# A two-layer hybrid transformer on one core: low parts of layer 0's mixing weights on GpSimd, and eight modulation chunks ahead of the projections

## The chip, the core and the metric

The kernel runs on one core of a Trainium2 chip. The metric is the time of one execution on the device in microseconds; the kernel before took 2669.51 us in the median of three runs (2668.06 to 2669.59).

## What is computed

Two layers run over 256 latent and 256 context tokens of width 1024, all in fp32. Each layer has a mixing sub-layer (attention and a convolution branch side by side) and a channel sub-layer (dense SwiGLU in layer 0, top-2-of-8 experts in layer 1). Both are modulated: a vector `mod = silu(c) @ w_ada[l] + b_ada[l]` of 6 x 1024 numbers gives shift, scale and gate of either sub-layer. The mixing sub-layer, cut to what matters here:

```
sh1, sc1, gt1, sh2, sc2, gt2 = split(silu(c) @ w_ada[l] + b_ada[l], 6)
h = rmsnorm(x, g_mix[l]) * (1 + sc1) + sh1
p = h @ w_in[l]                                   # q, k, v, conv a and g, gates
attn = attention(rope(rmsnorm(q)), rope(rmsnorm(k)), v)
z = depthwise_conv31(a * sigmoid(g)) + db
conv = silu(layernorm(z)) @ w_conv_o[l]
x = x + gt1 * ((sigmoid(ga) * (attn @ w_attn_o[l]) + sigmoid(gc) * conv) @ w_out[l])
```

## The kernel before

**Products in three parts.** A product of fp32 numbers is made of three matmuls over rounded parts: high x high, high x low, low x high. So each weight chunk (1024 KB, 128 x 2048 elements) passes four engines: SyncE (SP) loads it into one of two slots of `raw`; ScalarE (ACT) copies it to `w_hi` (`split` at L483 ff., the copy is L488), which rounds it; VectorE (DVE) subtracts, `w_lo = raw - w_hi` (`split`, L803); TensorE (PE) multiplies (L1307). The semaphores `raw_loaded`, `hi_done`, `lo_done` and `mm_done` count chunks. ACT may overwrite a `w_hi` slot once the chunk two back is multiplied; SP may overwrite a `raw` slot once its low part is made. Two slots mean that the parts of a chunk are made while PE is busy with the chunk ahead of it.

**Phases.** `PHASES` lists the weight matrices in the order of the program. In layer 0: `ag_a` (first half of the convolution input), `q`, `kv`, `ag_b` (second half), then the attention proper, `attn_o`, `ga`, `gc` (gates), `conv_o`, `w_out`, `ffn_up`, `ffn_down`. A pair of chunks is one turn of a loop that every engine runs for itself, `phase(...)`; on DVE a turn is: low part of the odd chunk, evacuation of the even one, other work, low part of the next even chunk, evacuation of the odd one, other work. Each engine does its instructions in the order in which they are written.

**DVE's other work.** The depthwise convolution is 31 taps per channel block (L963, L966), spread over the phases as `between`: 24 taps in a turn of `q`, 32 in `kv`, two with each unit of the attention, 26 in a turn of `attn_o` or `ga`. Between them stand the sums for the head norms (L919), the head norms and rotary (L925 to L944) in `ag_b`, and behind `ga` the sum over channels of the convolution (L1096), which PE spreads to all partitions (L1370) after the first pair of `gc`.

**Modulation.** `w_ada` of a layer is 24 chunks of 256 columns. A chunk is loaded, multiplied by PE with the two condition vectors (`ada`, L1386), copied to a row by ACT (`ada_copy`, L525), turned to columns by PE (`ada_turn`, L1394), and added to the bias by DVE (`ada_add`, L843) into `mods`. Of layer 0, eleven chunks (`ADA_FIRST`) run ahead of the projections through four slots; the other 13 run beside phases (`ADA_PHASES`), one per turn of a loop, with one slot `ada_raw`. The first norm (L877 on) waits for all eleven. Ahead of the projections the order on SP is: conditions, two modulation chunks, the constants, two chunks, x (two halves), five chunks, the first two weight chunks, two chunks. POOL only fills constants (L472 to L475).

## Time and profile before

| | us |
|---|---|
| median of three runs | 2669.51 |
| the profiled execution | 2670.67 |
| its span, first to last instruction | 2668.9 |
| PE busy | 2429.7 (91%) |
| DVE busy | 1838.4 (69%) |
| ACT busy | 1399.6 (52%) |
| POOL busy | 0.7 (0%) |
| mean granted clock of TensorE | 0.965 |

Times below count from the start of the span. Layer 0's mixing sub-layer lies ahead of 650 us, its SwiGLU goes to about 1060, and layer 1 takes the rest. Matmuls are pipelined and their ends are modelled, so PE's busy time is not time at its peak. A wait is put down to the event that came last.

### The profile page before, as it was taken

How to read it: one execution, taken by the hardware profiler on the slowest of the kernel's cores; microseconds unless marked ns; L12 is line 12 of the kernel's file. 1: busy time of each engine (PE TensorE's matmuls, PEld its weight loads, DVE VectorE, ACT ScalarE, POOL GpSimd, SP SyncE). 2: the span in 40 equal slices, each digit the busy share in tenths (PEclk: the TensorE clock that was granted, in tenths of full speed). 3: DMA queues.
4: the chain of work that ended last, by engine and by line, in shares of the span. 5: the costliest groups of instructions: out<-in, count | busy, mean ns of one | idle time of the engine just before them, and what ended most of it. 6: DMA issues, size and time to landing. Idle time of an engine off the chain costs nothing.

```text
span 2668.9 us, 35772 instructions
## 1 busy us (share of the span) xinstructions
PE 2429.7 (91%) x12864; PEld 1972.1 (74%) x12865; DVE 1838.4 (69%) x1970; ACT 1399.6 (52%) x1330; POOL 0.7 (0%) x8
## 2 busy tenths in 40 slices
PE   5998889798999997978887999999999999999997
PEld 2796567575887785966776777878787878787876
DVE  1477989554332334768954888888888787878886
ACT  2323643334333324446344676767676767677664
POOL 0000000000000000000000000000000000000000
PEclk9999999898999997989987999999999999999999
DMA  8332013222434232630443898989899989999994
GB/s 277 112 122 99 1 48 110 95 95 91 129 126 141 85 98 85 221 111 22 153 156 115 307 355 317 357 320 346 326 346 330 346 329 343 328 334 341 328 351 160
DMA packets 338951, 557.53 MB, mean 209 GB/s; under 512 B 9920, under 2 KB 177600, under 8 KB 338880
## 3 DMA queue, kind: packets, MB, share of 16 engines
q1 hardware_dynamic: 338880, 556.57, 59.8%
q8 instruction: 46, 0.75, 0.1%
q14 instruction: 25, 0.20, 0.0%
HBM read 555.49 MB, written 1.05 MB: 209 GB/s over the span
## 4 chain that ended last, share of the span: by engine, by line
PE 68%; DVE 20%; issue 5%; ACT 4%; DMA 1%; DVEq 1%; SPq 0%; ACTq 0%
PE ps L1307 55%; PE ps L1585 7%; DVE w_lo L1216 5%; DVE conv L966 4%; DVE w_lo L803 2%; DMA ada_first<-in_w_ada 1%; PE ps L1546 1%; DVE x L1240 1%; PE ps L1386 1%; DVE nbias L1010 1%; PE ps L1570 1%; DVE prob L1026 1%; ACT h_hi L551 1%; ACT normed L548 1%; DVE prob_more L1026 1%
## 5 line engine op out<-in xcount | busy, mean ns | idle before, releaser
L1216 DVE TENSOR_TENSOR w_lo<-moe_raw,w_hi 128x2048 fp32r<-128x2048 f32 x252 | 567.0, 2285 | 29.5 <-ACT w_hi L731 26.2
L731 ACT ACTIVATE w_hi<-moe_raw 128x2048 fp32r<-128x2048 f32 x216 | 413.7, 1919 | 140.9 <-PE ps L1307 96.7
L1307 PE MATMUL ps<-w_hi,xe_hi 128*128 128x512 f32 x1008 | 399.6, 396 | 18.1 <-DVE w_lo L1216 13.1
L1307 PE MATMUL ps<-w_lo,xe_hi 128*128 128x512 f32 x1008 | 393.8, 391 | 0.0
L1307 PE MATMUL ps<-w_hi,xe_lo 128*128 128x512 f32 x1008 | 393.6, 390 | 0.0
L1307 PE MATMUL ps<-h_hi,w_hi 128*128 128x512 f32 (+1 forms) x864 | 329.7, 382 | 66.2 <-DVE w_lo L803 43.8
L803 DVE TENSOR_TENSOR w_lo<-raw,w_hi 128x2048 fp32r<-128x2048 f32 x106 | 242.4, 2289 | 213.3 <-ACT w_hi L488 213.3
L1216 DVE TENSOR_TENSOR w_lo<-raw,w_hi 128x2048 fp32r<-128x2048 f32 x126 | 288.6, 2291 | 65.2 <-ACT w_hi L731 35.4
L1307 PE MATMUL ps<-h_lo,w_hi 128*128 128x512 f32 (+1 forms) x864 | 320.1, 370 | 0.0
L1307 PE MATMUL ps<-h_hi,w_lo 128*128 128x512 f32 (+1 forms) x864 | 319.3, 370 | 0.0
L488 ACT ACTIVATE w_hi<-raw 128x2048 fp32r<-128x2048 f32 x106 | 202.3, 1909 | 171.0 <-PE ps L1307 170.8
L966 DVE SCALAR_TENSOR_TENSOR conv<-zpad,dw,conv (+2 forms) x480 | 260.3, 611 | 0.3
L1307 PEld LDWEIGHTS ps<-h_hi,w_hi 128*128 128x128 f32 x864 | 172.6, 200 | 113.4 <-DVE w_lo L803 40.8
L1307 PEld LDWEIGHTS ps<-w_hi,xe_hi 128*128 128x128 f32 x1008 | 189.9, 188 | 60.8 <-DVE w_lo L1216 18.5
L731 ACT ACTIVATE w_hi<-raw 128x2048 fp32r<-128x2048 f32 x108 | 206.9, 1916 | 39.0 <-PE ps L1307 39.0
L1585 PE MATMUL ps<-w_hi,hu_hi 128*128 128x512 f32 x504 | 203.8, 404 | 18.9 <-DVE w_lo L1216 18.9
L1307 PEld LDWEIGHTS ps<-w_hi,xe_lo 128*128 128x128 f32 x1008 | 189.8, 188 | 40.8
L1307 PEld LDWEIGHTS ps<-w_lo,xe_hi 128*128 128x128 f32 x1008 | 190.1, 189 | 37.9
L1585 PE MATMUL ps<-w_hi,hu_lo 128*128 128x512 f32 x504 | 196.8, 390 | 0.0
L1585 PE MATMUL ps<-w_lo,hu_hi 128*128 128x512 f32 x504 | 196.4, 390 | 0.0
L1307 PEld LDWEIGHTS ps<-h_hi,w_lo 128*128 128x128 f32 x864 | 172.8, 200 | 25.2
L1307 PEld LDWEIGHTS ps<-h_lo,w_hi 128*128 128x128 f32 x864 | 173.4, 201 | 22.5 <-issue 0.2
(262 smaller groups left out, 3531.6 us busy)
## 6 DMA issues: line engine op xcount, KB each, us to landing
moe_raw<-in_w_moe_down SPq DMA_DIRECT2D x126, 1024.0 KB, 7.0
moe_raw<-in_w_moe_gate SPq DMA_DIRECT2D x108, 1024.0 KB, 7.0
raw<-in_w_moe_up SPq DMA_DIRECT2D x108, 1024.0 KB, 7.0
raw<-in_w_in SPq DMA_DIRECT2D x44, 1024.0 KB, 5.1
ada_raw<-in_w_ada SPq DMA_DIRECT2D x37, 1024.0 KB, 5.7
raw<-in_w_moe_gate SPq DMA_DIRECT2D x18, 1024.0 KB, 7.2
moe_raw<-in_w_moe_up SPq DMA_DIRECT2D x18, 1024.0 KB, 7.3
ada_first<-in_w_ada SPq DMA_DIRECT2D x11, 1024.0 KB, 11.7
```

What stands on the lines that cost most here:

```text
L488: nc.scalar.activation(w_hi[s][:], raw[:, s, :], ACT.Copy).then_inc(hi_done, 1)
L548: own.step(nc.scalar.activation(buf[:, k, seg_], buf[:, k, seg_], ACT.Identity, bias=mods[:, (l * NMOD + shift) * KT + k, g:g + 1], scale= ...
L551: nc.scalar.activation(h_hi[:, k, 0:T], buf[:, k, 0:T], ACT.Copy).then_inc(h_hi_done, 1)
L731: nc.scalar.activation(moe_parts(slot_)[0], moe_slot(slot_), ACT.Copy).then_inc(hi_done, 1)
L803: V.tensor_tensor(w_lo[s][:], raw[:, s, :], w_hi[s][:].bitcast(f32), ALU.subtract).then_inc(lo_done, 1)
L966: own.step(V.scalar_tensor_tensor(out=out, in0=z, scalar=wt, in1=out, op0=ALU.mult, op1=ALU.add))
L1010: V.tensor_reduce(nbias[:, j:j + 2], ps[:, 2 + j:4 + j, 0:K], AX.X, ALU.max, negate=True).then_inc(nbias_done, 1)
L1026: V.tensor_scalar(p, p, rinv[:, j:j + 1], None, ALU.mult).then_inc(prob_done, 1)
L1216: V.tensor_tensor(lo, moe_slot(slot_), hi.bitcast(f32), ALU.subtract).then_inc(lo_done, 1)
L1240: ins = V.scalar_tensor_tensor(out=x[:, k, 0:SEQ], in0=ps[:, BACK_BANKS[a], b * SEQ:(b + 1) * SEQ], scalar=mods[:, ((DEPTH - 1) * NMOD + 5 ...
L1307: ins = mm(out, lhs, rhs, start=first and a == 0, stop=last and a == len(parts) - 1)
L1585: ins = mm(ps[:, 6 + half, :], lhs[:, 2 * a + k, :], rhs[:, k, c], start=opens, stop=True, skip_group_check=True)
```

## The change

Two things are edited. First, the phases `q`, `kv`, `ag_b`, `attn_o`, `ga`, `gc` and `conv_o` of layer 0 (`POOL_SPLITS`) have their low parts computed by POOL, which runs a loop of its own over their chunks, 26 subtractions; DVE's `phase` leaves them out there. The chunks covered run from the second of `q` to the first of `w_out`. All other low parts stay with DVE, and at `w_out` DVE waits for POOL's last one.

Second, eight modulation chunks instead of eleven run ahead of the projections. They are loaded in pairs, four transfers of 128 x 8 x 512 elements into four places, so no load waits for a place. The norm's scale waits for these eight, which are shift and scale. The squares of x stand behind three `ada_copy` instead of five. The other 16 chunks go beside phases as before, two of them beside `gc`, and one, number 15 (`ADA_TURNS`), into the transposes between `ag_b` and the attention: SP loads it behind `ag_b`, PE multiplies it ahead of the transposes and turns it after the fifth group, and waits for its add before the attention. Late rows go to `ada_late_row` in place of `diag`.

```diff
@@ -55,9 +55,12 @@
 
 
 ADA = NMOD * D // CC
-ADA_PHASES = {"ag_a": 0, "q": 2, "kv": 4, "ag_b": 5, "attn_o": 7, "ga": 9, "conv_o": 11}
-ADA_FIRST = ADA - 13
-ADA_SLOTS = 4
+ADA_FIRST = 8
+ADA_TURNS = 15
+ADA_PHASES = ({"ag_a": 8, "q": 10, "kv": 12, "ag_b": 13, "attn_o": 16, "ga": 18, "gc": 20, "conv_o": 22},
+              {"ag_a": 11, "q": 13, "kv": 15, "ag_b": 16, "attn_o": 18, "ga": 20, "conv_o": 22})
+ADA_EARLY = ("ag_a", "q", "kv", "ag_b")
+X_AFTER = 3
 STRIP = 32
 STRIPS = P // STRIP
 MOE_RAW = 6
...
@@ -81,6 +84,7 @@
     _n += _c
 DENSE_CHUNKS = _n
 LAST_PHASE = PHASES[-1][:2]
+POOL_SPLITS = [(_name, 0) for _name in ("q", "kv", "ag_b", "attn_o", "ga", "gc", "conv_o")]
 
 
 class Chain:
...
@@ -402,20 +412,20 @@
                     if name == "ffn_up":
                         ada_load(l + 1, i, ada_raw[:], ada_loaded)
                     else:
-                        ada_load(l, i + (ADA_FIRST + ADA_PHASES[name]), ada_raw[:], ada_loaded)
+                        ada_load(l, i + ADA_PHASES[l][name], ada_raw[:], ada_loaded)
 
             for name, l, chunks in PHASES:
                 if BASE[name, l] == 0:
                     for j in range(ADA_FIRST):
-                        if j >= ADA_SLOTS:
-                            sp.wait_ge(ada_done, j - ADA_SLOTS + 1)
-                        ada_load(0, j, ada_first[:, j % ADA_SLOTS, :], ada_first_loaded[j % ADA_SLOTS])
-                        if j == ADA_FIRST - 3:
+                        if j % 2 == 0:
+                            sp.dma_start(ada_first[:, j // 2], A["w_ada"][0].rearrange("(t p) c -> p t c", p=P)[:, :, ds(j * CC, 2 * CC)]).then_inc(
+                                ada_first_loaded[j // 2], 16)
+                        if j == ADA_FIRST - 1:
                             load(name, l, 0, wait=False)
-                        if j == ADA_SLOTS - 1:
+                        if j == 1:
                             sp.dma_start(x[:, :, 0:SEQ], A["x_t"].rearrange("(k p) t -> p k t", p=P)).then_inc(x_loaded, 16)
                             sp.dma_start(x[:, :, SEQ:TOK], A["ctx_t"].rearrange("(k p) t -> p k t", p=P)).then_inc(x_loaded, 16)
-                        if j != 1:
+                        if j != 0:
                             continue
                         for dst, nm in ((ident, "ident"), (rope, "rope"), (dw, "dw"), (vecs, "vecs"), (g_final, "g_final"),
                                         (qk_gain, "qk_gain"), (b_ada, "b_ada"), (strip_sum, "strip_sum")):
...
@@ -474,6 +487,13 @@
             nc.gpsimd.memset(eps_t[:], EPS).then_inc(fills, 1)
             nc.gpsimd.memset(ones[:], 1.0).then_inc(fills, 1)
 
+            for name, l in POOL_SPLITS:
+                with pool.Fori(0, COUNT[name, l] // 2) as i:
+                    for s, n in ((1, i * 2 + (BASE[name, l] + 1)), (0, i * 2 + (BASE[name, l] + 2))):
+                        pool.wait_ge(hi_done, n + 1)
+                        pool.wait_ge(lo_done, n)
+                        nc.gpsimd.tensor_tensor(w_lo[s][:], raw[:, s, :], w_hi[s][:].bitcast(f32), ALU.subtract).then_inc(lo_done, 1)
+
 
         @block.scalar
         def _(act):
...
@@ -568,7 +588,7 @@
                     whole(*PHASES[[p[:2] for p in PHASES].index(("ag_a", l)) - 1][:2])
                 squares(normed, x, TOK, sq_done)
                 if l == 0:
-                    for j in range(ADA_FIRST // 2, ADA_FIRST):
+                    for j in range(X_AFTER, ADA_FIRST):
                         ada_copy(j, j % 2)
                         if j == ADA_FIRST - 2:
                             root(0, TOK)
...
@@ -617,6 +637,8 @@
 
 
                 for g, (kind, t, a) in enumerate(turn_groups(l)):
+                    if (l, g) == (0, 2):
+                        ada_copy(ADA_TURNS, "early")
                     act.wait_ge(turn_done, turn_base(l) + g + 1)
                     dst = q_fm[:, 4 * a:4 * a + 4, t * P:(t + 1) * P] if kind == "q" else k_fm[:, :, t * P:(t + 1) * P]
                     nc.scalar.activation(dst, ps[:, 6 + g % 2, :].rearrange("p (b c) -> p b c", b=4), ACT.Copy).then_inc(turn_copied, 1)
...
@@ -808,15 +830,17 @@
                 stop = pairs if stop is None else stop
                 last = (name, l) == LAST_PHASE and stop == pairs
                 by = 2 if name == "ffn_down" else 1
+                here = (name, l) not in POOL_SPLITS
 
                 def body(i, more=True):
                     for b in range(by):
                         n = n0 + 2 * by * i + 2 * b
-                        split(n + 1, 1)
+                        if here:
+                            split(n + 1, 1)
                         evacuate(i * by + b, n, 0, b)
                         if between:
                             between(i, 0)
-                        if more:
+                        if more and here:
                             split(n + 2, 0)
                         evacuate(i * by + b, n + 1, 1, b)
                         j = ada_number(name, l, i)
...
@@ -873,7 +897,7 @@
                         ada_add(j)
                     split(0, 0)
                 row = (l * NMOD + scale) * KT
-                dve.wait_ge(mods_done, l * ADA + (ADA_FIRST if scale == 1 else ADA))
+                dve.wait_ge(mods_done, l * ADA + (D // CC * 2 if scale == 1 else ADA))
                 own.step(V.scalar_tensor_tensor(out=scale1[:], in0=mods[:, row:row + KT, :], scalar=1.0,
                                                 in1=vecs[:, which, l, :].unsqueeze(2).to_broadcast([P, KT, 2]), op0=ALU.add, op1=ALU.mult))
                 dve.wait_ge(spread_done, nrm + 1)
...
@@ -998,6 +1022,8 @@
                     phase("ag_b", l, e_ag("ag_b"), i, i + 1, between=norm_heads)
                 own.wait()
                 V.memset(rinv[:], 0.0).then_inc(qk_ready, 1)
+                if l == 0:
+                    ada_add(ADA_TURNS, 5)
 
 
                 U, G0 = units(l), unit_base(l)
...
@@ -1115,6 +1141,8 @@
                         dve.wait_ge(z_hi_done, l * KT + b + 1)
                         V.tensor_tensor(z_lo[:, b, 0:T], conv[:, b, 0:T], z_hi[:, b, 0:T].bitcast(f32), ALU.subtract).then_inc(z_ready, 1)
                 phase("conv_o", l, e_co)
+                if l == 0:
+                    dve.wait_ge(lo_done, BASE["w_out", l] + 1)
                 phase("w_out", l, e_out, 0, 1)
                 phase("w_out", l, e_out, 1, 2)
                 add_squares(ff_normed, T, KT - 2, KT, 2 * l + 1)
...
@@ -1376,9 +1407,9 @@
 
             def ada(j, first=False):
 
-                raw_ = (ada_first[:, j % ADA_SLOTS, :] if first else ada_raw[:]).rearrange("p (t c) -> p t c", c=CC)
+                raw_ = ada_first[:, j // 2, :, j % 2 * CC:(j % 2 + 1) * CC] if first else ada_raw.rearrange("p (t c) -> p t c", c=CC)
                 if first:
-                    pe.wait_ge(ada_first_loaded[j % ADA_SLOTS], (j // ADA_SLOTS + 1) * 16)
+                    pe.wait_ge(ada_first_loaded[j // 2], 16)
                 else:
                     pe.wait_ge(ada_loaded, (j - ADA_FIRST) * 16 + 16)
                 for k in range(KT):
...
@@ -1420,6 +1451,8 @@
 
                 pe.wait_ge(qk_ready, l + 1)
                 pe.wait_ge(mods_done, ada_number("ag_b", l, 1) + 1)
+                if l == 0:
+                    ada(ADA_TURNS)
                 for g, (kind, t, a) in enumerate(turn_groups(l)):
                     tg = turn_base(l) + g
                     if tg >= 2:
...
@@ -1431,7 +1464,11 @@
                             block_ = k_dup[:, t, b, :, :].rearrange("p a d -> p (a d)")
                         ins = nc.tensor.transpose(ps[:, 6 + g % 2, b * P:(b + 1) * P], block_, ident[:])
                     ins.then_inc(turn_done, 1)
+                    if (l, g) == (0, 4):
+                        ada_turn(ADA_TURNS, "early", 5)
                 pe.wait_ge(turn_copied, turn_base(l + 1))
+                if l == 0:
+                    pe.wait_ge(mods_done, ADA_TURNS + 1)
                 for s in range(2):
                     pe.wait_ge(evac[s], BASE["attn_o", l] // 2)
 
```

What moves, engine by engine. SP's queue at the start, before: two modulation chunks, the constants, two more chunks, x, five chunks, two weight chunks, two chunks.

```order
L422 DMA b_ada<-in_b_ada 128x96
L422 DMA strip_sum<-in_strip_sum 128x2
L395 DMA ada_first<-in_w_ada 128x8x256 x2
L416 DMA x<-in_x_t 128x8x256
L417 DMA x<-in_ctx_t 128x8x256
L395 DMA ada_first<-in_w_ada 128x8x256 x5
L390 DMA raw<-in_w_in 128x8x256 x2
L395 DMA ada_first<-in_w_ada 128x8x256 x2
L395 DMA ada_raw<-in_w_ada 128x8x256
```

And now, where one load of 512 columns is a pair of chunks:

```order
L432 DMA b_ada<-in_b_ada 128x96
L432 DMA strip_sum<-in_strip_sum 128x2
L426 DMA x<-in_x_t 128x8x256
L427 DMA x<-in_ctx_t 128x8x256
L421 DMA ada_first<-in_w_ada 128x8x512 x3
L400 DMA raw<-in_w_in 128x8x256 x2
L405 DMA ada_raw<-in_w_ada 128x8x256
```

Nothing stands now between x and the last modulation chunk but modulation chunks; the first weight chunks (`raw`) have gone behind it.

DVE in the phase `kv`, before, from the sum of squares of q on (`ss` the sums, `conv` the taps, `mods` the add of a modulation chunk, `w_lo` the low parts):

```order
L919 TENSOR_REDUCE ss<-qk_tmp 128x64
L803 TENSOR_TENSOR w_lo_54<-raw,w_hi_52 128x2048
L966 SCALAR_TENSOR_TENSOR conv<-zpad,dw,conv 128x512 x16
L803 TENSOR_TENSOR w_lo_53<-raw,w_hi_51 128x2048
L843 TENSOR_TENSOR mods<-ps,b_ada 128x4
L966 SCALAR_TENSOR_TENSOR conv<-zpad,dw,conv 128x512 x16
L919 TENSOR_REDUCE ss<-qk_tmp 128x16
L980 RECIPROCAL ss<-ss 128x64
L981 RECIPROCAL ss<-ss 128x16
L803 TENSOR_TENSOR w_lo_54<-raw,w_hi_52 128x2048
```

And now:

```order
L943 TENSOR_REDUCE ss<-qk_tmp 128x64
L990 SCALAR_TENSOR_TENSOR conv<-zpad,dw,conv 128x512 x16
L867 TENSOR_TENSOR mods<-ps,b_ada 128x4
L990 SCALAR_TENSOR_TENSOR conv<-zpad,dw,conv 128x512 x16
L943 TENSOR_REDUCE ss<-qk_tmp 128x16
L1004 RECIPROCAL ss<-ss 128x64
L1005 RECIPROCAL ss<-ss 128x16
L949 TENSOR_TENSOR q_tm<-q_tm,ss 128x1024
```

The three low parts are gone, and the taps stand right behind the sum.

DVE behind the phase `ga`, before, from the sum over channels (into `diag`) through the first and second pair of `gc`:

```order
L1096 TENSOR_REDUCE diag<-conv 128x512
L803 TENSOR_TENSOR w_lo_54<-raw,w_hi_52 128x2048
L803 TENSOR_TENSOR w_lo_53<-raw,w_hi_51 128x2048
L1100 SCALAR_TENSOR_TENSOR conv<-ps,conv 128x512 x8
L1105 TENSOR_TENSOR diag<-conv_sq 128x512
L1105 TENSOR_TENSOR diag<-diag,conv_sq 128x512 x6
L803 TENSOR_TENSOR w_lo_54<-raw,w_hi_52 128x2048
L803 TENSOR_TENSOR w_lo_53<-raw,w_hi_51 128x2048
L859 RECIPROCAL col<-col 128x4
```

And now:

```order
L1122 TENSOR_REDUCE diag<-conv 128x512
L867 TENSOR_TENSOR mods<-ps,b_ada 128x4
L1126 SCALAR_TENSOR_TENSOR conv<-ps,conv 128x512 x8
L1131 TENSOR_TENSOR diag<-conv_sq 128x512
L1131 TENSOR_TENSOR diag<-diag,conv_sq 128x512 x6
L867 TENSOR_TENSOR mods<-ps,b_ada 128x4
L883 RECIPROCAL col<-col 128x4
```

Four low parts are gone, and two adds of modulation chunks, which wait for PE, have come in.

## Rows read from the trace of the kernel before

**Rows 1.** The page, part 1: busy time, share of the span, instructions.

```profile
PE 2429.7 (91%) x12864; PEld 1972.1 (74%) x12865; DVE 1838.4 (69%) x1970; ACT 1399.6 (52%) x1330; POOL 0.7 (0%) x8
```

**Rows 2.** Stretches: us, busy time of each engine, PEclk, DMA share, GB/s.

```profile
0.00:65.33 65.33, 35.01 (x230) 19.21 (x232) 12.25 (x28) 15.90 (x31) 0.72 (x8) 1.00 0.88 277
...
168.46:254.52 86.06, 76.05 (x445) 65.04 (x445) 75.77 (x111) 28.41 (x25) 0.00 (x0) 0.94 0.30 100
...
366.47:529.20 162.73, 145.62 (x668) 114.81 (x668) 122.89 (x146) 43.40 (x40) 0.00 (x0) 0.97 0.31 104
```

**Rows 3.** DMA, 0 to 60 us: rate in 40 slices; issues, KB, us to landing.

```profile
GB/s 0 55 346 349 355 358 321 318 347 349 348 349 348 347 348 349 348 348 349 348 354 342 350 348 347 350 347 350 348 349 347 348 347 93 14 11 0 0 191 386
...
ada_first<-in_w_ada SPq DMA_DIRECT2D x11, 1024.0 KB, 11.7
raw<-in_w_in SPq DMA_DIRECT2D x2, 1024.0 KB, 12.6
x<-in_x_t SPq DMA_DIRECT2D x1, 1024.0 KB, 11.0
```

**Rows 4.** Timeline of PE at the start: start, us, instruction, idle before it.

```profile
49.64 1.94 PE L1386 MATMUL ps<-ada_first,cs 128*32 128x256 f32 x16 [6.15 <-DMA ada_first<-in_w_ada]
...
65.33 0.76 PE L1307 MATMUL ps<-h_hi,w_hi 128*128 128x512 f32 x1 [5.74 <-DVE h_lo L886]
```

**Rows 5.** Waits of PE, 168.46 to 254.6 and 366.47 to 529.2: us, times, longest.

```profile
PE ps L1307 <- DVE w_lo L803: 8.5, 2, 6.0
...
PE ps L1307 <- DVE w_lo L803: 14.0, 7, 8.7
```

**Rows 6.** The chain that ended last, in order of time: start, us, what.

```profile
156.42 11.70 PE ps L1307 x96
...
177.01 4.33 DVE ss L919
181.34 2.21 DVE w_lo L803
...
183.59 13.28 PE ps L1307 x96
...
197.25 0.16 DVE mods L843
197.41 10.60 DVE conv L966 x16
208.01 1.14 DVE ss L919
...
210.85 1.92 ACT w_hi L488
...
212.86 2.30 DVE w_lo L803
```

**Rows 7.** Two chunks of the second gate phase, columns as in rows 2.

```profile
485.71:499.30 13.59, 13.59 (x49) 11.05 (x50) 2.15 (x1) 0.00 (x0) 0.00 (x0) 0.81 0.48 156
512.70:523.87 11.17, 11.17 (x51) 9.27 (x51) 2.29 (x1) 1.21 (x1) 0.00 (x0) 1.00 0.82 282
```

**Rows 8.** Groups of POOL instructions: busy us, mean ns, idle before.

```profile
L472 POOL MEMSET cs<- 128x256 f32 x1 | 0.3, 311 | 0.3 <-POOLq L1692 0.3
...
L473 POOL MEMSET mean_w<- 128x1 f32 x1 | 0.1, 98 | 0.0
```

**Rows 9.** Timeline of PE: the turn and the product of a modulation chunk.

```profile
95.17 0.50 PE L1394 MATMUL ps<-strip_sum,diag 128*128 128x2 f32 x4
...
179.99 1.07 PE L1386 MATMUL ps<-ada_raw,cs 128*32 128x256 f32 x16
```

**Rows 10.** The page, part 6: DMA issues, KB each, us to landing.

```profile
raw<-in_w_in SPq DMA_DIRECT2D x44, 1024.0 KB, 5.1
ada_raw<-in_w_ada SPq DMA_DIRECT2D x37, 1024.0 KB, 5.7
```

**Rows 11.** Timeline of DVE in the phase ag_b, as rows 4.

```profile
229.22 1.29 DVE L910 TENSOR_TENSOR zpad<-ps,sig 128x512 f32<-128x512 f32 x2 [5.61 <-PE ps L1307]
```

More of the change, by code:

```diff
@@ L194, in build @@
         ada_raw = at("ada_raw", r1 + 94 * KB, [P, CHUNK])
-        ada_first_row = at("ada_first_row", r5, [P, 2, CC])
-        ada_first = at("ada_first", r3, [P, ADA_SLOTS, CHUNK])
+        ada_first_row = at("ada_first_row", r6 + 4 * KB, [P, 2, CC])
+        ada_late_row = at("ada_late_row", r1 + 92 * KB, [P, CC])
+        ada_first = at("ada_first", r2, [P, ADA_FIRST // 2, KT, 2 * CC])
         w_hi_3 = at("w_hi_3", top, [P, CHUNK], f32r)
@@ L256, in build @@
         cs_zeroed, cs_done = sem("cs_zeroed"), sem("cs_done")
-        ada_first_loaded = [sem(f"ada_first_loaded{a}") for a in range(ADA_SLOTS)]
+        ada_first_loaded = [sem(f"ada_first_loaded{a}") for a in range(ADA_FIRST // 2)]
         ada_loaded, ada_done, ada_copied, ada_turned, mods_done = (sem(n) for n in ("ada_loaded", "ada_done", "ada_copied", "ada_turned", "mods_done"))
@@ L294, in ada_row, with ada_place @@
         def ada_row(b):
-            return diag.rearrange("p t c -> p (t c)")[:, 0:CC] if b is None else ada_first_row[:, b, :]
+            if b == "early":
+                return diag.rearrange("p t c -> p (t c)")[:, 0:CC]
+            return ada_late_row[:] if b == "late" else ada_first_row[:, b, :]
+        def ada_place(name):
+            return "early" if name in ADA_EARLY else "late"
         def tokens(l):
@@ L327, in ada_number @@
         def ada_number(name, l, i):
-            if name in ADA_PHASES:
-                return i + (l * ADA + ADA_FIRST + ADA_PHASES[name])
+            if name in ADA_PHASES[l]:
+                return i + (l * ADA + ADA_PHASES[l][name])
             return i + (l + 1) * ADA if name == "ffn_up" else None
@@ L426, in _ @@
                     load_beside(name, l, i)
+                if (name, l) == ("ag_b", 0):
+                    sp.wait_ge(ada_done, ADA_TURNS)
+                    ada_load(0, ADA_TURNS, ada_raw[:], ada_loaded)
             sp.wait_ge(mm_done, DENSE_CHUNKS)
@@ L503, in body @@
                     if j is not None:
-                        ada_copy(j)
+                        ada_copy(j, ada_place(name))
                     evacuate(i, n + 1, 1)
@@ L520, in _, with ada_copy @@
             nc.scalar.activation(cs[:, :, 0:2], cvec[:], ACT.Silu).then_inc(cs_done, 1)
-            def ada_copy(j, b=None):
+            def ada_copy(j, b):
                 act.wait_ge(ada_done, j + 1)
-                nc.scalar.activation(ada_row(b), ps[:, 4 + (b or 0), 0:CC], ACT.Copy).then_inc(ada_copied, 1)
+                nc.scalar.activation(ada_row(b), ps[:, 5 if b == 1 else 4, 0:CC], ACT.Copy).then_inc(ada_copied, 1)
             def squares(dst, src_, T, done):
@@ L562, in _ @@
                 if l == 0:
-                    for j in range(ADA_FIRST // 2):
+                    for j in range(X_AFTER):
                         ada_copy(j, j % 2)
@@ L867, in norm @@
                 if nrm == 0:
-                    for j in range(ADA_FIRST // 2, ADA_FIRST - 2):
+                    for j in range(X_AFTER, ADA_FIRST - 2):
                         ada_add(j)
@@ L893, in _ @@
                 if l == 0:
-                    for j in range(ADA_FIRST // 2):
+                    for j in range(X_AFTER):
                         ada_add(j)
@@ L1351, in body @@
                         if j is not None:
-                            (ada_turn if s else ada)(j)
+                            if s:
+                                ada_turn(j, ada_place(name))
+                            else:
+                                ada(j)
                 if block_ready:
@@ L1387, in ada, with ada_turn @@
                 ins.then_inc(ada_done, 1)
-            def ada_turn(j, b=None):
+            def ada_turn(j, b, bank=6):
                 pe.wait_ge(ada_copied, j + 1)
@@ L1393, in ada_turn @@
                 for a in range(2):
-                    ins = mm(ps[:, 6, 2 * a:2 * a + 2], ada_row(b)[:, a * P:(a + 1) * P], strip_sum[:], start=True, stop=True)
+                    ins = mm(ps[:, bank, 2 * a:2 * a + 2], ada_row(b)[:, a * P:(a + 1) * P], strip_sum[:], start=True, stop=True)
                 ins.then_inc(ada_turned, 1)
```

4 lines of the change are left out of this document (2 added, 2 removed).

## The prediction

> **What bounds the kernel now.** I read the shares first: TensorE (PE) is busy 91% of the span, VectorE (DVE) 69%, and POOL (GpSimd) 0.7 us in all, so POOL is an empty engine [rows 1]. Shares are averages, so the second view is the table by stretch, for the part of the program that the change touches [rows 2]. Up to 65.33 us nothing is projected: PE is busy 35 of 65 us with small work while DMA moves 277 GB/s. From 168.46 (keys and values, second half of the convolution input) DVE is busy 75.8 of 86 us; from 366.47 (attention output, gates) it is 122.9 of 162.7. PE should be the bound in both and isn't.
>
> Third, the start. The DMA view shows a flat 347 to 350 GB/s until about 49 us, so bytes bound it [rows 3]: eleven modulation chunks of 1024 KB, two halves of x, two weight chunks, some 0.6 MB of constants. PE's timeline shows what they hold up: the product of the tenth chunk waits for DMA until 49.64, and the first projection starts at 65.33, 15.7 us after that landing [rows 4].
>
> Fourth, who PE waits for: in the 86 us stretch 8.5 us in two waits and in the 163 us stretch 14.0 us in seven, all ended by DVE's low part of a weight chunk [rows 5]. The chain says why: DVE does its queue in order, so a 2.2 us subtraction stands behind 4.33 us of a sum, or behind 10.60 us of convolution taps [rows 6]. Each long wait also costs speed behind it: the chunk after the 8.7 us wait had a granted clock of 0.81 and took 13.59 us, the same shape later ran at 1.00 in 11.17 [rows 7]; 1.00 is the 2.4 GHz level, and 0.81 is a mix of it with 1.2 GHz.
>
> **The start: -12.0 us.** Ahead of the tenth chunk's landing lie ten modulation chunks, two halves of x, two weight chunks and the constants; in the change, ahead of the eighth chunk's landing, eight, two, none and the constants. Four transfers of 1.049 MB fewer, at 348 GB/s, are 12.05 us. The 15.7 us behind the landing keep their order (product, mean, square root, scale, first block), so the first projection starts near 53.3. Is the next-last thing early enough? The squares of x now wait for three modulation copies instead of five, and x itself lands one transfer pair earlier in the order, so the sum is there before the mean asks; the two weight chunks come next in the queue and land about 6 us after the last modulation chunk, still before the split that needs them. Ends: 9 (the wider transfers run 10% slower) and 13.
>
> **What a subtraction costs on POOL.** No row shows one. The nearest are two memsets: 256 elements in 311 ns, one element in 98 ns [rows 8], so 0.835 ns an element and 0.1 fixed. Two inputs read one after the other with the write beside them make 3.5 us for 2048; three streams one after another 5.2. I take 4.4, the middle, since nothing tells which; DVE's own 2.3 [rows 6] is a lower end. The Trainium skill, GPSIMD Engine Reference, section "Performance versus the Vector engine", gives 4,497 ns for a two-input fp32 instruction of this length. By it the sum below would change by 0.1 us. POOL has room either way: a high part can be made once the chunk two back is multiplied, so 11.17 less ACT's 1.92 leaves 9.2 us.
>
> **Keys to transposes: -0.3 us.** Row by row [rows 6]: the first sum of squares ends at 181.34. Today the subtraction follows, and PE, free from 181.06 [rows 9], starts the second key/value chunk at 183.59 and runs it slowly in 13.28. Now it starts at 181.1 and takes 11.7, as the chunk at 156.42 did; with its 0.5 us turn the modulation add comes at 193.4 instead of 197.25. Taps of 10.60 and the second sum of 1.14 end at 205.1 instead of 209.15, 4.0 earlier. ACT needs 1.7 and then 1.92 for the next high part (208.7), POOL 4.4 (213.1), against 215.16 today: 2.1 remain, since here POOL is itself on the path and gives back 2.1. PE still idles in front of this chunk [rows 6]. Behind it PE bounds the stretch up to the transposes. There one modulation chunk is put in: 1.07 and 0.50 of PE [rows 9] and a copy on ACT of some 0.3 us, +1.9 in all. Also, SyncE now holds the first attention-output chunks back until this chunk is loaded: two landings of 5 to 6 us [rows 10] after the fifteenth product, inside the 11.2 us chunk [rows 7] that PE then runs; cost nothing, or a few us if a landing is late, as ACT's copy and PE's turn stand behind it.
>
> **Attention output to the norm of the convolution: -13.0 us.** The seven waits (14.0) go, and the slow chunk gets back 13.59 - 11.17 = 2.4: 16.4. Two modulation chunks come into the second gate phase: 2 x (1.07 + 0.50) = 3.1. That is -13.3; 0.3 stays with waits for a sigmoid that come next. What is late next is DVE's channel sum of the convolution: PE comes to the broadcast behind it 13 us earlier, near 487, and the sum ends near 480 without the subtractions. Some 6 us of margin.
>
> Everything else (attention, output projection, both feed-forward parts, layer 1) keeps its order: 0. The sum is -25.3. The profiled execution took 2670.67 (span 2668.9) and would take 2645.4; the median of the three runs is 1.2 lower, so I forecast **2644 us**.
>
> **Rivals.**
> 1. *DVE stands still while POOL subtracts.* Nothing in the trace runs POOL beside DVE, so the cost to DVE lies between nothing and the whole subtraction. The nearest row speaks for nothing: 16 taps take 10.60 us, 0.66 each, with DMA, PE and ACT all at work on the same memory [rows 6]. But POOL is another engine than these. Priced at 4.4 us each: between the first sum and the transposes six subtractions cost DVE 26.4 instead of 13.7; DVE no longer idles the 5.6 us that it stands in front of a product there [rows 11], so +7, with the modulation chunk +9. From 366 on, ten of them put 44 us on DVE; with 104 taps (69), eight evacuations (10, some 1.2 each), the channel sum (7) and the first product (12) the sum ends near 503 and the broadcast comes 4 us later than its 499.3 today: +4 instead of -13. With the start -12 that is +1, 2670. At 3.5 us a piece it is 2656, at 5.2 2683: it decides from about 4.3 us of standstill each, and ends slower beyond. A standstill is hardly shorter than the subtraction itself, so I put this rival between 4.4 and 5.2, at **2676 us**. The Trainium skill, SBUF — State Buffer, section "Who interferes with whom", states this rule: a VectorE instruction with two SBUF inputs and a GpSimd instruction that reads SBUF exclude each other for a whole instruction. Taps and head norms are such instructions; no run so far shows it.
> 2. *The start gains less*, because the 2 MB transfers with rows twice as wide reach only the 277 GB/s mean: 11.1 MB at that rate take 8 us more, and the start gives 4: **2652**.
> 3. *Another wait takes the place* of the low parts in the gates: PE then waits for DVE's evacuations, behind taps as well, and half the gain is lost: 2644 + 6.5, **2651**.
>
> **How the numbers follow.** Forecast 0.55, rival 1 0.24, rival 2 0.07, rival 3 0.14. A measurement of this kernel tells 0.2%, some 5 us, from no change. Of rival 1 about a third each is faster, same and slower; the other cases are faster, and 0.03 more goes to slower for a POOL subtraction beyond its 9.2 us of room, which PE would wait for 26 times. That makes faster 0.81, same 0.08, slower 0.11. The forecast's own range is 2639 to 2652. Up to 2671 the rivals 2 and 3 and the cheaper half of rival 1 are in; some 0.15 beyond it and a little below 2639 stay out. Range 2639 to 2671.
>
> **What would show it.** First projection near 53 us; POOL subtractions of 4 to 5 us each, 26 of them; taps still 0.66 us beside them (rival 1: single taps of 3 to 5 us wherever POOL is busy); no waits of PE for low parts from attention output to the second gate phase and a granted clock of 1.00 there; the channel sum done before PE asks. I am wrong if DVE's busy time grows from 168 to 530 us although its subtractions are gone, or if the first projection stays beyond 58 us.

## The result and the profile after

| | us |
|---|---|
| change, median of 8 executions | 2661.80 (2656.99 to 2662.22) |
| before, beside them, median of 8 | 2669.35 (2665.91 to 2669.98) |
| ratio, 95% interval | 0.9969 (0.9958 to 0.998) |
| the profiled execution of the change | 2659.04, span 2657.2 |

The change gains 7.6 us (0.3%; no change lies outside the interval), where 25 were forecast: faster, and by less than a third of the forecast. Its span is 11.7 us shorter than the span before, and the rows below account for that; other executions of it are up to 3.2 us longer than the profiled one, and no profile here shows where.

The page of the change, part 1, answers to [rows 1]:

```profile
PE 2423.2 (91%) x12864; PEld 1969.0 (74%) x12865; DVE 1845.8 (69%) x1944; ACT 1399.8 (53%) x1330; POOL 147.8 (6%) x34
```

DVE has 26 subtractions fewer, 59 us at 2.28, and is busy 7.4 us longer. From 168 to 530 us alone it is busy 310.1 us, not 297.3: the prediction named that growth as a sign of being wrong.

The start, as in [rows 3, 4]: the DMA view of the change from 0 to 60 us, then PE's timeline.

```profile
GB/s 0 52 319 411 406 363 316 324 348 350 353 380 386 392 382 386 390 388 384 386 390 380 355 348 347 256 19 0 89 342 268 0 114 374 211 0 0 0 0 0
...
ada_first<-in_w_ada SPq DMA_DIRECT2D x4, 2048.0 KB, 15.0
```

```profile
34.20 0.99 PE L1425 MATMUL ps<-strip_sum,ada_first_row 128*128 128x2 f32 x4 [1.14 <-DVE mods L867]
35.12 1.93 PE L1417 MATMUL ps<-ada_first,cs 128*32 128x256 f32 x16
...
50.81 0.76 PE L1335 MATMUL ps<-h_hi,w_hi 128*128 128x512 f32 x1 [5.74 <-DVE h_lo L910]
```

The first projection starts 14.5 us earlier than at 65.33. The steady slices run at 380 to 390 GB/s, not 348, and the next-last product (35.12) no longer waits for its data. The tail behind it is 15.7 us, as before.

PE's waits in the change, first from 352.4 to 518 us (attention output to the gates), the answer to the second line of [rows 5], and then busy time by stretch with columns as in [rows 2]: attention output to gates, and the first 3.65 us of that.

```profile
PE ps L1401 <- DVE diag L1122: 7.7, 1, 7.7
PE ps L1335 <- POOL w_lo L495: 4.8, 2, 4.6
```

```profile
352.49:518.05 165.56, 149.96 (x708) 117.60 (x708) 136.20 (x137) 43.96 (x42) 72.58 (x12) 0.95 0.35 115
...
352.49:356.14 3.65, 3.65 (x10) 2.83 (x10) 0.00 (x0) 0.74 (x1) 2.75 (x1) 0.56 0.02 4
```

The 14.0 us of waits for low parts have become 4.8, and one wait of 7.7 for the channel sum has come: DVE is late. The two timelines of the change from there show why, first POOL's, then DVE's:

```profile
429.82 8.00 POOL L495 TENSOR_TENSOR w_lo<-raw,w_hi 128x2048 fp32r<-128x2048 f32 x1 [5.44 <-ACT w_hi L508]
440.98 5.19 POOL L495 TENSOR_TENSOR w_lo<-raw,w_hi 128x2048 fp32r<-128x2048 f32 x1 [3.16 <-ACT w_hi L508]
455.51 10.44 POOL L495 TENSOR_TENSOR w_lo<-raw,w_hi 128x2048 fp32r<-128x2048 f32 x1 [9.35 <-ACT w_hi L508]
```

```profile
433.35 18.00 DVE L990 SCALAR_TENSOR_TENSOR conv<-zpad,dw,conv  x14
451.28 1.21 DVE L1085 TENSOR_TENSOR merged<-merged,sig 128x1024 f32 x1
452.42 8.03 DVE L990 SCALAR_TENSOR_TENSOR conv<-zpad,dw,conv  x12
...
461.58 17.88 DVE L990 SCALAR_TENSOR_TENSOR conv<-zpad,dw,conv  x14
479.50 7.03 DVE L1122 TENSOR_REDUCE diag<-conv 128x512 f32<-128x4096 f32 x1
```

The run of 12 taps takes 8.03 us, 0.66 a tap: none of them is held, though POOL's row of 10.44 us is open from 455.51 on. The runs of 14 on either side take 18 us; the last run of 14 before the change took 9.4. In each of the two, two single taps are recorded with about 5.0 us. POOL's rows vary because POOL waits as well: alone a subtraction takes 4.6 us, and up to 10.44 while DVE runs tap after tap. Summed from the start of the attention output to the start of the channel sum, the group of taps reads so, before (366.47 to 476.32 us) and in the change (352.49 to 479.5):

```profile
L966 DVE SCALAR_TENSOR_TENSOR conv<-zpad,dw,conv x104 | 69.6, 744 | 0.0
L803 DVE TENSOR_TENSOR w_lo<-raw,w_hi 128x2048 fp32r<-128x2048 f32 x8 | 18.3, 2285 | 1.1 <-ACT w_hi L488 1.1
```

```profile
L990 DVE SCALAR_TENSOR_TENSOR conv<-zpad,dw,conv x104 | 105.0, 1081 | 0.0
```

The same 104 taps take 35.4 us more, and the eight subtractions that went were worth 18.3: 17.1 us lost, and the stretch is 17.2 us longer (127.0 against 109.85; DVE idles 13.5 us in it, 13.8 before).

By milestones, before and after: first projection 65.33 and 50.81; transposes 254.52 and 241.34; attention output 366.47 and 352.49; second chunk of `gc` 485.71 and 466.00; channel sum ends 483.5 and 486.5; PE's broadcast of it 499.13 and 486.58; last chunk of `gc` ends 523.87 and 512.28. The gain grows to 19.7 us at the second chunk of `gc` and is down to 11.6 at the end of its last.

### The profile page after: what moved, and what is told of

It reads as the page before. It is cut to its first block, busy times and chain, and to the rows that moved or that the text cites. A ratio compares the mean times of both kernels' runs of the same rounds, so it can differ in the third digit from the quotient of the medians.

```text
span 2657.2 us, 35852 instructions
## 1 busy us (share of the span) xinstructions
PE 2423.2 (91%) x12864; PEld 1969.0 (74%) x12865; DVE 1845.8 (69%) x1944; ACT 1399.8 (53%) x1330; POOL 147.8 (6%) x34
## 4 chain that ended last, share of the span: by engine, by line
PE 66%; DVE 21%; issue 7%; ACT 4%; DVEq 1%; DMA 1%; POOL 0%; SPq 0%; ACTq 0%; POOLq 0%
PE ps L1335 53%; PE ps L1622 7%; DVE conv L990 6%; DVE w_lo L1244 5%; PE ps L1583 1%; PE ps L1417 1%; DVE x L1268 1%; DVE w_lo L825 1%; DVE nbias L1036 1%; DVE prob L1052 1%; PE ps L1607 1%; ACT h_hi L571 1%; DVE diag L877 1%; ACT normed L568 1%; DVE prob_more L1052 1%
## 5 line engine op out<-in xcount | busy, mean ns | idle before, releaser
L1244 DVE TENSOR_TENSOR w_lo<-raw,w_hi 128x2048 fp32r<-128x2048 f32 x126 | 288.7, 2291 | 65.1 <-ACT w_hi L753 35.2
L825 DVE TENSOR_TENSOR w_lo<-raw,w_hi 128x2048 fp32r<-128x2048 f32 x80 | 183.1, 2291 | 202.9 <-ACT w_hi L508 202.9
L990 DVE SCALAR_TENSOR_TENSOR conv<-zpad,dw,conv (+2 forms) x480 | 304.5, 703 | 0.3
L1335 PEld LDWEIGHTS ps<-h_hi,w_lo 128*128 128x128 f32 x864 | 171.7, 199 | 25.3
```

Of the source, the lines that this page charges most:

```text
L825: V.tensor_tensor(w_lo[s][:], raw[:, s, :], w_hi[s][:].bitcast(f32), ALU.subtract).then_inc(lo_done, 1)
L990: own.step(V.scalar_tensor_tensor(out=out, in0=z, scalar=wt, in1=out, op0=ALU.mult, op1=ALU.add))
L1244: V.tensor_tensor(lo, moe_slot(slot_), hi.bitcast(f32), ALU.subtract).then_inc(lo_done, 1)
L1335: ins = mm(out, lhs, rhs, start=first and a == 0, stop=last and a == len(parts) - 1)
```

## The experiments

**The start alone.** Everything of the change except POOL's part; DVE makes all low parts.

```diff
-POOL_SPLITS = [(_name, 0) for _name in ("q", "kv", "ag_b", "attn_o", "ga", "gc", "conv_o")]
+POOL_SPLITS = []
```

> The changed kernel with every low part back on VectorE; only the start and the places of the modulation chunks differ from the kernel before. My theory (the whole gain of the change is the start, -14.5 us, and GpSimd's subtractions give VectorE nothing net, since a VectorE instruction with two inputs in SBUF stands still while GpSimd subtracts): first projection at 51 us as in the change, PE's waits for low parts between attention output and the second gate phase back at about 14 us, and the time within 3 us of the changed kernel, 2657 to 2663. Rival (the subtractions on GpSimd do carry part of the gain, and the start loses some later): 2666 or more.

Measured: 2658.91 us, ratio 0.9958 (0.9944 to 0.9972). No tap is longer than 0.76 us, and the waits for low parts are back (12.0 in seven, the longest 7.8). So without POOL the change is no slower than with it. Its gain of 10.5 is less than the 14.5 of the first projection. Three parts of the difference are seen. Ahead of the transposes PE waits 2.3 us for DVE, 0.8 more than before the change, and the modulation chunk put there takes 1.9 us (granted clock 0.50, the 1.2 GHz level; 1.07 in the change). And the two chunks beside `gc` cost PE 3.1 us, as forecast. The profiled execution, 2662.32, is the slowest of the five (2657.30 to 2662.32).

**POOL alone.** The kernel before, with POOL's loop, DVE's omission and the wait at `w_out`, and nothing of the start.

```diff
+POOL_SPLITS = [(_name, 0) for _name in ("q", "kv", "ag_b", "attn_o", "ga", "gc", "conv_o")]
...
-                        split(n + 1, 1)
+                        if here:
+                            split(n + 1, 1)
```

> The kernel before with the low parts of the seven phases on GpSimd and nothing else changed. My theory: 2666 to 2674, no gain: single taps of 5 us next to each subtraction, the channel sum of the convolution ends later than in the kernel before and PE waits for it. Rival (GpSimd's part gains and the start's part is what fell short): 2656 or less.

Measured: 2677.98 us, ratio 1.0029 (1.0019 to 1.0038): slower than before. Its group of subtractions, then PE's waits from 371 to 530 us:

```profile
L483 POOL TENSOR_TENSOR w_lo<-raw,w_hi 128x2048 fp32r<-128x2048 f32 x26 | 145.6, 5601 | 442.9 <-ACT w_hi L496 442.6
```

```profile
PE ps L1382 <- DVE diag L1106: 8.0, 1, 8.0
PE ps L1319 <- POOL w_lo L483: 6.9, 3, 5.6
```

The pattern is that of the change, 18.8 us later at the broadcast (505.34 against 486.58). This half of the change costs 8.6 us by itself.

**Reads or writes?** POOL's loop written out, with a memset of the low part in place of the subtraction; the products with low parts of these weights are zero.

```diff
-                with pool.Fori(0, COUNT[name, l] // 2) as i:
+                for i in range(COUNT[name, l] // 2):
...
-                        nc.gpsimd.tensor_tensor(w_lo[s][:], raw[:, s, :], w_hi[s][:].bitcast(f32), ALU.subtract).then_inc(lo_done, 1)
+                        nc.gpsimd.memset(w_lo[s][:].bitcast(f32), 0.0).then_inc(lo_done, 1)
```

> The changed kernel in which GpSimd, in place of each subtraction, fills the same low part with zeros: a write of the same 128 x 2048 elements with no read (the low x high products of these phases are left out of the result). If what holds VectorE up is GpSimd's reading of SBUF: all taps 0.66 to 0.75 us, also beside the fills, the channel sum 25 us earlier or bounded by PE, and the time near my forecast for no standstill, 2640 to 2646. If GpSimd's writes hold VectorE up as well: single taps of about 2 us next to each fill of 1.8 us, and 2646 to 2654.

Measured in one execution: 2640.49 us, 28.9 less than the kernel before beside it, where the forecast, with no standstill in it, had 25.3. A memset is shorter than a subtraction (1.81 us), so it needed a partner of its own length that reads: the same kernel with a copy, so that low parts hold the raw weights.

```diff
-                        nc.gpsimd.memset(w_lo[s][:].bitcast(f32), 0.0).then_inc(lo_done, 1)
+                        nc.gpsimd.tensor_copy(w_lo[s][:], raw[:, s, :]).then_inc(lo_done, 1)
```

> The change with GpSimd's loop written out and its subtraction replaced by a copy of the raw chunk (one input read instead of two, one output written), so the low parts hold the raw weights and not what is left over from the high parts. With a memset in that place (no reads) the time was 2640.5 and no tap stood longer than 0.76 us. Theory (any GpSimd instruction that reads SBUF holds VectorE's two-input operations while it lasts): taps of the copy's own length, 2 to 2.6 us, appear, and the time lies between 2643 and 2653. Rival (only a second input holds VectorE): no tap over 0.8 us, 2639 to 2642.

Its time, 2516.11, can't be used: other values send the tokens to fewer expert blocks, late in the program (96 loads of `w_moe_up` into `raw` instead of 108). The mixing part can. Three views: the line of the taps (count, then shortest, median and longest in ns) with the memset, the same with the copy, and POOL's timeline with the copy.

```profile
L990 DVE SCALAR_TENSOR_TENSOR conv<-zpad,dw,conv x480: 466/612/755, 109.0 to 1298.9; - x98, 128x512 f32<-128x512 f32 x31, 128x256 f32<-128x256 f32 x31
```

```profile
L990 DVE SCALAR_TENSOR_TENSOR conv<-zpad,dw,conv x480: 465/609/2428, 109.1 to 1298.9; - x98, 128x512 f32<-128x512 f32 x31, 128x256 f32<-128x256 f32 x31
```

```profile
424.87 1.90 POOL L495 CAST w_lo<-raw 128x2048 fp32r<-128x2048 f32 x1 [10.36 <-ACT w_hi L508]
436.10 1.95 POOL L495 CAST w_lo<-raw 128x2048 fp32r<-128x2048 f32 x1 [9.33 <-ACT w_hi L508]
```

A copy of 1.9 us puts one tap to 2.4; a memset of 1.8 us puts none on this line beyond 0.76. These taps have two tensor inputs. Reading holds them, writing alone doesn't, and one input of POOL's is enough. The line leaves out the first tap of each channel block, which has one tensor input (L987, a `tensor_scalar`). One of them met a memset, and it was held: POOL's row, then DVE's.

```profile
106.58 1.81 POOL L495 MEMSET w_lo<- 128x2048 f32 x1 [105.34 <-ACT w_hi L508]
```

```profile
106.60 2.08 DVE L987 TENSOR_SCALAR conv<-zpad,dw,vecs  x1 [0.42 <-DVE zpad L934]
```

Without POOL no tap of L987 takes more than 0.55 us (the start alone). So a write can hold DVE too, in another kind of instruction; one event shows it, and no run here looks further. The cost of the copy is small: eight such taps, 13 us of standstill from 340 to 500 us, and the last chunk of `gc` ends at 491.9, as with the memset (491.6), since DVE still had that much slack (its channel sum ended at 465.1, 2.6 us before PE's broadcast).

**Four quarters.** Each subtraction of POOL cut into four of 512 columns.

```diff
-                        nc.gpsimd.tensor_tensor(w_lo[s][:], raw[:, s, :], w_hi[s][:].bitcast(f32), ALU.subtract).then_inc(lo_done, 1)
+                        for c in range(4):
+                            ins = nc.gpsimd.tensor_tensor(w_lo[s][:, c * 512:(c + 1) * 512], raw[:, s, c * 512:(c + 1) * 512],
+                                                          w_hi[s][:, c * 512:(c + 1) * 512].bitcast(f32), ALU.subtract)
+                        ins.then_inc(lo_done, 1)
```

> The change with each of GpSimd's subtractions cut into four instructions of 128 x 512. Theory (one GpSimd instruction that reads SBUF holds a two-input VectorE operation for its whole length, and lets go at its end): one piece takes 1.1 to 1.3 us, no tap stands longer than about 1.9 us (the longest of the change was 5.1), GpSimd waits for VectorE and VectorE for GpSimd in turn, so the whole subtraction takes 5 to 8 us; the time is 2652 to 2662, near the change's 2661.8, since the same reads have to be done. Rival (GpSimd gets and keeps its turn over all four pieces): taps of 5 us stay and the time is the change's within 2 us.

Measured: 2662.23 us, the change's time. The taps' line of the change, the same line here, and POOL's group here:

```profile
L990 DVE SCALAR_TENSOR_TENSOR conv<-zpad,dw,conv x480: 467/614/5120, 111.5 to 1317.1; - x98, 128x512 f32<-128x512 f32 x31, 128x256 f32<-128x256 f32 x31
```

```profile
L993 DVE SCALAR_TENSOR_TENSOR conv<-zpad,dw,conv x480: 466/609/1787, 108.3 to 1318.9; - x98, 128x512 f32<-128x512 f32 x31, 128x256 f32<-128x256 f32 x31
```

```profile
L496 POOL TENSOR_TENSOR w_lo<-raw,w_hi 128x512 fp32r<-128x512 f32 x104 | 174.7, 1711 | 397.6 <-ACT w_hi L511 397.3
```

The longest tap is 1.79 us, one tap and one quarter, and it comes 32 times from 340 to 500 us instead of nine times 3.9 to 5.1. The total is the same, 33 us against 35. A turn lasts one instruction, and the length of POOL's instruction sets only how the cost is cut up.

**POOL for the gates alone.** POOL keeps four low parts, from the second chunk of `gc` to the first of `conv_o`.

```diff
-POOL_SPLITS = [(_name, 0) for _name in ("q", "kv", "ag_b", "attn_o", "ga", "gc", "conv_o")]
+POOL_SPLITS = [("gc", 0)]
...
+                if here and (name, l) == ("conv_o", 0):
+                    dve.wait_ge(lo_done, n0 + 1)
```

> The changed kernel with GpSimd making the low parts of the phase gc alone (its second to fourth chunk and the first of conv_o); VectorE makes all others, and waits for GpSimd's last one ahead of conv_o. My theory (the price is 5 us of VectorE for each subtraction, whatever it buys): here it buys the longest wait, 8.7 us behind the channel sum and 2.4 us of slow clock, for about two standstills on the path, so PE reaches the broadcast some 9 us earlier than in the kernel with the start alone: 2646 to 2652. Rival (the standstills cost as much as they free wherever they are put): within 3 us of the kernel with the start alone.

Measured: 2649.2 us, ratio 0.9919 (0.9906 to 0.9933), faster than both kernels. One tap stands (5.18 us), and the second chunk of `gc` starts at 467.1 instead of the start alone's 474.5. Is that POOL's work, or only that one low part no longer queues behind the channel sum?

**The order alone.** The start alone, with DVE subtracting that low part ahead of the sum.

```diff
+                if l == 0:
+                    split(BASE["gc", l] + 1, 1)
                 own.wait()
                 V.tensor_reduce(acc[:, 0:T], conv[:, :, 0:T].rearrange("p k t -> p t k"), AX.X, ALU.add).then_inc(csum_done, 1)
-                phase("gc", l, none, 0, 1)
+                phase("gc", l, none, 0, 1, first=not (l == 0))
```

> The start alone with every low part on VectorE, as in the run of the start alone, and one thing more: in the first layer the low part of the second gate chunk (the one PE waits for at the channel sum) is subtracted ahead of the channel sum's reduce instead of behind it. Theory (VectorE has the time, only its order made PE wait there): PE starts that chunk at 466 to 469 us instead of 474.5, the reduce ends 2.3 us later (474.5), the spread stands right behind the chunk (478 to 480), the last gate chunk ends at 503 to 506 instead of 513.0, and the time is 2648 to 2652, as with GpSimd kept for the gate alone (2649.2). Rival (the time there came from GpSimd's two gate subtractions being off VectorE): the reduce and all behind it shift by 2.3 us and the kernel takes 2656 to 2661.

Measured: 2650.96 us, ratio 0.9934 (0.9918 to 0.9951). The last chunk of `gc` ends at 501.2, not 513.0; of these 11.8 us 2.3 lie ahead of the edit (attention output at 352.85 against 355.16 in the two profiled executions), 9.5 behind it. Most of what POOL bought at this place is had by an order on DVE, with no POOL at all.

**A second order.** The order alone, and the attention output's first low part moved behind the memset that frees the transposes.

```diff
                 V.memset(rinv[:], 0.0).then_inc(qk_ready, 1)
+                if l == 0:
+                    split(BASE["attn_o", l], 0)
```

> As the run before, and in the first layer the low part of the attention output's first chunk is subtracted behind the memset that lets the transposes go, where VectorE stands idle 6.2 us, instead of ahead of the last convolution gating. Theory: PE's last modulation chunk starts 2.3 us earlier (238.3 instead of 240.6), the attention ends 1.5 to 2.5 us earlier (attention output from 352.5 to 353.7 instead of 355.2), and the time is 2645.5 to 2650, 1.5 to 3 us under the run before. Rival (PE or the softmax gives that back inside the attention, as it did with the 3 us between the start alone and the change): within 1 us of the run before.

Measured: 2649.95 us (2648.73 to 2652.26): 1.0 us less than the order alone, at the edge of both the theory's range and the rival's. The attention output starts at 352.1 against 352.9, where the theory had 1.5 to 2.5 us. In the profiled execution that lead is lost to the clock. Stretches of this kernel, columns as in [rows 2] with PE alone: the first chunk of `attn_o`, the third of `ga`, the chunk behind that, and the first of `gc`.

```profile
348.00:366.00 18.00, 15.82 (x87) 0.91 0.18 59
...
427.00:441.00 14.00, 13.28 (x60) 0.88 0.23 75
441.00:453.00 12.00, 11.97 (x64) 1.00 0.52 175
454.00:468.00 14.00, 13.51 (x64) 0.88 0.23 76
```

Three chunks take 12.8 to 13.0 us instead of 11.2 to 11.5, 1.5 each; in the order alone all of them run at 1.00. In each some eight products in a row take 0.63 us instead of 0.39: a dip to the 1.2 GHz level, behind pauses of PE of 1.5 to 1.7 us. The order alone has pauses of 1.7 and 1.6 us in two of these places and no dip, so the pause by itself doesn't tell; what does stays open. At the end of `gc` this kernel is 3.3 us behind the order alone, and at the end of the span level with it (2648.7 and 2648.5): it gets the time back in layer 1. One profiled execution of each doesn't show that the dips come from the edit. The change has the first of these dips as well (the 0.56 above).

**Row length at the start.** The start alone, with the eight early chunks in eight 1 MB transfers.

```diff
-                        if j % 2 == 0:
-                            sp.dma_start(ada_first[:, j // 2], A["w_ada"][0].rearrange("(t p) c -> p t c", p=P)[:, :, ds(j * CC, 2 * CC)]).then_inc(
-                                ada_first_loaded[j // 2], 16)
+                        sp.dma_start(ada_first[:, j // 2, :, j % 2 * CC:(j % 2 + 1) * CC],
+                                     A["w_ada"][0].rearrange("(t p) c -> p t c", p=P)[:, :, ds(j * CC, CC)]).then_inc(
+                            ada_first_loaded[j // 2], 16)
...
-                    pe.wait_ge(ada_first_loaded[j // 2], 16)
+                    pe.wait_ge(ada_first_loaded[j // 2], 32)
```

> The start alone with its eight early modulation chunks loaded by eight transfers of 1 MB, whose rows are 1 KB, instead of four of 2 MB with rows of 2 KB; PE waits for both halves as it did. Theory (the length of the rows sets the rate): slices of the steady part show 345 to 352 GB/s as in the kernel before, not 380 to 390, the second pair lands 1 to 2.5 us later than at 22.8, and the first projection starts at 51.5 to 53.5 instead of 50.8 to 50.9. Rival (the rate came from fewer, larger transfers or from their place, not from the rows): 380 to 390 GB/s stay and the projection starts within 0.4 us of 50.9.

Measured in one execution: 2664.3 us. Its DMA view and the first projection:

```profile
GB/s 0 72 325 353 333 278 347 358 359 349 350 348 347 350 345 349 349 349 347 348 347 349 347 350 344 348 344 117 8 8 249 381 61 23 285 358 32 0 0 0
```

```profile
53.05 0.77 PE L1335 MATMUL ps<-h_hi,w_hi 128*128 128x512 f32 x1 [5.74 <-DVE h_lo L910]
```

The rate is back at 348 and the projection starts at 53.05, 12.3 us earlier than before the change. The wide transfers are worth 2.2 us here. This edit changes the size of a transfer with the length of its rows (1 MB and 1 KB, or 2 MB and 2 KB), so it doesn't part those two.

**Both orders of the gate, and the squares earlier.** The order alone in both layers, with `X_AFTER = 2`.

```diff
-X_AFTER = 3
+X_AFTER = 2
...
-                if l == 0:
+                if True:
                     split(BASE["gc", l] + 1, 1)
```

> The start alone with the gate's second low part ahead of the channel sum in both layers (the run of the one changed order did it in the first), and the squares of the first norm behind two of the early modulation chunks instead of three. In that run the second layer's gate chunk waited 4.7 us at 1315.1 for a low part behind a reduce of 3.72 us, and the first norm's squares began at 25.1, with PE then waiting 1.1 us for VectorE. Theory: the second layer gains 2 to 4 us, the start 0.5 to 1.5 us (the first projection starts at 49.4 to 50.4 instead of 50.90), and the time is 2645.5 to 2648.5 instead of 2651.0. Rival (the second layer's reduce and what hangs on it move back by the 2.3 us that its gate gains, and the start is bound by PE's own modulation work at the lower clock): 2649.5 to 2652.

Measured: **2646.82 us**, ratio 0.9921 (0.9904 to 0.9938), the fastest that computes everything. DVE's timeline in layer 1:

```profile
1303.93 5.64 DVE L990 SCALAR_TENSOR_TENSOR conv<-zpad,dw,conv  x14
1309.46 2.30 DVE L825 TENSOR_TENSOR w_lo<-raw,w_hi 128x2048 fp32r<-128x2048 f32 x1
1311.66 3.90 DVE L1124 TENSOR_REDUCE diag<-conv 128x256 f32<-128x2048 f32 x1
```

Layer 1's second chunk of `gc` starts at 1311.8 instead of 1315.1 and the third ends at 1324.0 instead of 1329.5. The start moved only from 50.90 to 50.75: the squares began at 17.2 instead of 25.1, and the square root still came behind PE's products. That half of the expectation missed.

## Why the prediction was wrong

**The failed step is "What a subtraction costs on POOL": a price for POOL, and nothing for DVE.** The price itself held: 4.4 us forecast, 4.6 measured for one alone. The Trainium skill, GPSIMD Engine Reference, section "Performance versus the Vector engine", has 4,497 ns, and the trace agrees within 3% (4.59 to 4.63 us for those that met nothing). But the forecast then let DVE work on beside it. Each subtraction that meets taps makes one of them stand for most of its length: from attention output to the channel sum nine taps stand, 35.4 us in all, against 18.3 us of subtractions removed. A POOL subtraction costs DVE more there than the DVE subtraction that it replaces.

That is **rival 1**, at 0.24. The runs show its mechanism for the taps with two tensor inputs: the standstill goes with POOL's reads (copy against memset), lasts one POOL instruction (quarters), and is there without the start (POOL alone). The Trainium skill, SBUF — State Buffer, section "Who interferes with whom", states this rule; by it a memset, which reads nothing, should leave taps with two SBUF inputs alone, and the trace agrees (2.4 us beside a copy, at most 0.76 beside a memset). The rival's row of evidence against it, 16 taps of 0.66 us beside DMA, PE and ACT, was about engines that turned out not to bear on it, as the text itself noted.

**Rival 1's size was too high**, but not where it counted taps. At 4.4 us a piece it came to +1 for the profiled execution, and it was put higher, at 2676; -11.7 was measured. From the attention output on it was near: reckoned from the kernel before's 366.47, as the rival does, the channel sum ended at 500.5 and the broadcast began at 500.6, against its 503 (its terms as printed add up to 508) and 4 us past 499.3. Nine taps stood for 35.4 us where it charged ten whole subtractions, 44. What it had too high is the stretch from keys to transposes, +9 against +1.3 measured; the start gave 2.5 us more than forecast, and the attention 0.8.

**Attention output to the norm of the convolution: -13.0 forecast, +2.4 measured** (the lead is 14.0 us when it begins, 11.6 at the end of `gc`). The 14.0 us of low-part waits did go down, to 4.8, and the two modulation chunks cost their 3.1 as forecast. Against that stand 7.7 us of the new wait for the channel sum, where 6 us of margin were forecast (the sum was to end near 480 and ended, reckoned as above, at 500.5), and two dips of the clock (1.5 us in the first chunk of `attn_o`, 1.3 in the second of `gc`), where full speed was forecast. Before, one dip of 2.4 stood there [rows 7]. -9.2 + 7.7 + 3.1 + 2.8 - 2.4 is +2.0; the rest is unassigned.

**The start: -12.0 forecast, -14.5 measured.** The mechanism was right (bytes ahead of the eighth chunk), the rate was not: 380 to 390 GB/s with the wide transfers, where the bounds named only a loss of 10%. At 348, with 1 MB transfers, the forecast holds to 0.3 us.

**Keys to transposes: -0.3 forecast (its own terms, -2.1 and +1.9, make -0.2), +1.3 measured.** The second key/value chunk started with no pause and in 11.8 us, as forecast. The second sum ended at 193.7, where 205.1 - 12.0 = 193.1 was forecast; that match is luck, as the start came 2.5 us earlier than forecast and a tap beside POOL stood for 5.1 us at 169.42. Then PE waited 10.9 us for POOL's low part, as forecast in kind; while POOL made it and the next, two rotations of the head norm took 5.0 and 5.1 us. The product of the modulation chunk put ahead of the transposes holds them back by 1.0 us: the lead is 13.2 where they start, 12.8 at the attention's first product and again 14.0 at the attention's end.

**Everything else: 0 forecast**, the lead is 11.6 us at the end of `gc` and 11.7 at the end of the span. That holds for the two profiled executions; the 4 us between it and the 7.6 of the medians are not placed.

Start alone and POOL alone add up to a gain of 1.9 (10.5 less 8.6), but together they gain 7.6. One part of this is seen: with the start alone PE waits 2.3 us for DVE ahead of the transposes, POOL takes a subtraction from DVE there and the wait is 1.4, and the transposes end 1.6 us earlier in the change (249.6 against 251.2). The rest stays open.

## What to carry to other kernels

An idle GpSimd is no free second VectorE: before work is moved there, count which VectorE instructions will run beside it, and charge them the whole length of what GpSimd reads. Better to move is work that falls where VectorE stands idle or runs instructions that aren't held, or work that only writes, once the trace shows what runs beside it (one tap of 0.54 us took 2.08 beside a memset). And look first whether the wait is one of order: one subtraction put ahead of a sum on the same engine gave 8 us, GpSimd's help at the same place 10.

## What the runs showed of the hardware

- POOL waits too: a subtraction of 4.6 us took up to 10.44 beside back-to-back taps, and a quarter had a mean of 1.71.
- The reduce over `conv` took 7.59 us beside a POOL subtraction (469.89, POOL for the gates alone) and 7.53 without (the order alone), and three copies out of PSUM beside POOL's rows in the change 1.22, as before: these weren't held. Taps, the head norm's gain (5.5 us instead of 1.2) and rotations, and the sum of squares in `diag` (4.9 instead of 0.7) were.
- A memset of POOL (1.81 us) left the two-input taps at 0.76 us or less, and held the one first tap (one tensor input) that it met for 2.08 us.
- 1 MB transfers with rows of 1 KB moved 348 GB/s, 2 MB transfers with rows of 2 KB 380 to 390.
- A dip of the granted clock cost 1.3 to 1.5 us a time, some six to eight products at 0.63 us, after pauses of PE of 1.5 to 4.6 us; after the pause of 8.7 us before the change it was 2.4 [rows 7]. Pauses of 1.6 and 1.7 us without a dip stand in the order alone.
